# Sixteen wide products in a row, then the sixteen narrow ones of both weight slots

## The diff under test

In a group, slots 0 to n - 2 are taken in pairs: the eight wides of the first, the eight wides of the second, then the eight narrows of the first and the eight of the second. If an odd slot is left over, it goes wides and then narrows as before. The last slot keeps its order. What a slot waits for and what it signals is the same, but the narrows of a pair's first slot, and with them its `slot_used`, stand behind the wides (and the aside) of the second.

```diff
         def group(lin, i, g, x, ready, aside=None):
 
-            p0 = lin.ends[g] - lin.lens[g]
-            for s in range(lin.lens[g]):
-                r = (p0 + s) % RING
+            p0, n = lin.ends[g] - lin.lens[g], lin.lens[g]
+
+            def wide(s, c, t):
+                pe.matmul(ps[:, lin.bank(g, t), :], whi[:, (p0 + s) % RING, c * 512 + t * P:c * 512 + (t + 1) * P],
+                          x[:, 2 * s + c, :], start=s + c == 0, stop=False)
+
+            def narrow(s, c, t):
+                return pe.matmul(ps[:, lin.bank(g, t), 0:T], wlo[:, (p0 + s) % RING, c * 512 + t * P:c * 512 + (t + 1) * P],
+                                 x[:, 2 * s + c, 0:T], start=False, stop=False)
+
+            def narrows(s):
+                pe.wait_ge(lo_done, lin.slot(i, p0 + s) + 1 + RING)
+                for c in range(2):
+                    for t in range(4):
+                        ins = narrow(s, c, t)
+                ins.then_inc(slot_used, 1)
+
+            for s in range(n - 1):
                 if aside:
                     aside(g, s)
-                whole = s < lin.lens[g] - 1
-                pe.wait_ge(*((hi_done, lin.slot(i, p0 + s) + 1) if whole else (lo_done, lin.slot(i, p0 + s) + 1 + RING)))
+                pe.wait_ge(hi_done, lin.slot(i, p0 + s) + 1)
                 for c in range(2):
                     ...
                     for t in range(4):
                         ...
+                        wide(s, c, t)
+                if s % 2:
+                    narrows(s - 1)
+                    narrows(s)
+            if n % 2 == 0:
+                narrows(n - 2)
+            s = n - 1
+            if aside:
+                aside(g, s)
+            pe.wait_ge(lo_done, lin.slot(i, p0 + s) + 1 + RING)
+            for c in range(2):
+                if ready:
+                    pe.wait_ge(ready[0], ready[1] + 2 * s + c + 1)
+                for t in range(4):
+                    if c == 0:
+                        wide(s, c, t)
+                    ins = narrow(s, c, t)
+                    if c == 1:
+                        ins = pe.matmul(ps[:, lin.bank(g, t), :], whi[:, (p0 + s) % RING, 512 + t * P:512 + (t + 1) * P],
+                                        x[:, 2 * s + 1, :], start=False, stop=True)
+                        if t < 3:
+                            ins.then_inc(tile_done, 1)
+            ins.then_inc(slot_used, 1)
```

More of the change, by code:

```diff
@@ L2331, in group @@
                 for c in range(2):
-                    kc = 2 * s + c
-                    first, last = kc == 0, kc == 2 * lin.lens[g] - 1
                     if ready:
-                        pe.wait_ge(ready[0], ready[1] + kc + 1)
+                        pe.wait_ge(ready[0], ready[1] + 2 * s + c + 1)
                     for t in range(4):
-                        if first:
+                        if s + c == 0:
                             pe.wait_ge(evac_done, lin.tile(i, g, t) + 1)
[L2339 to L2355, removed]
+                        wide(s, c, t)
```

## The computation

```python
# first block
h = h + concat([rwkv7(p), sparse_attention(p)]) @ w_mix_out     # p = rms_norm(h) @ w_in
h = h + cross_attention(rms_norm(h), rms_norm(mem)) @ w_o        # w_q, w_kv
h = h + square(relu(rms_norm(h) @ w_up)) @ w_down
x = rms_norm(h)
# second block, m = silu(c) @ ada_w + ada_b
u, v = split(gelu(modulate(rmsnorm(x), m0, m1) @ a_w_in))
x = x + m2 * ((u * chunk_mix(rmsnorm(v))) @ a_w_out)
z = dwconv(modulate(rmsnorm(x), m3, m4) @ ffn_w_up)              # width 3, then silu(g) * v
x = x + m5 * ((silu(g) * v) @ ffn_w_down)
out = rmsnorm(x)
```

## Baseline

| | |
|---|---|
| Time, median of 3 runs | 2790.45 us (2786.98 to 2791.21) |
| Profiled execution | 2791.55 us, its span 2789.7 us |
| Mean granted TensorE clock, share of full | 0.983 |
| TensorE busy | 2693.5 us, 97% of the span |
| VectorE, ScalarE busy | 2020.2 us (72%), 1397.7 us (50%) |
| Read from memory | 567.57 MB, 204 GB/s over the span |

### Profiler output for the unedited kernel

How to read it: one execution, slowest core, us unless ns; L and a number is a source line. 1 busy time by engine, 2 the same in 40 slices (tenths; PEclk the granted TensorE clock), 3 DMA queues, 4 the chain that set the end, 5 groups by cost and what they waited for, 6 DMA issues and landing times.

```text
span 2789.7 us, 49025 instructions
## 1 busy us (share of the span) xinstructions
PE 2693.5 (97%) x17934; PEld 2332.9 (84%) x17934; DVE 2020.2 (72%) x3173; ACT 1397.7 (50%) x2217; POOL 185.5 (7%) x227
## 2 busy tenths in 40 slices
PE   9999988798899999999999999999999999999997
PEld 8878777687788888888877888888878888888886
DVE  5576576577888888888888666668887656775675
ACT  5444564555544444444445454445465545554554
POOL 4500000410100000000030000000100000000002
PEclk9999999999899999999999999999999999999998
DMA  6555300553578787777768865577745555555553
GB/s 216 166 162 174 99 4 3 181 193 126 192 276 294 274 294 268 288 283 280 279 219 305 290 227 166 188 248 287 243 160 192 193 191 186 188 190 188 181 189 135
DMA packets 157712, 573.35 MB, mean 206 GB/s; under 512 B 17984, under 2 KB 18272, under 8 KB 157120
## 3 DMA queue, kind: packets, MB, share of 16 engines
q1 hardware_dynamic: 154368, 562.11, 58.3%
q10 hardware_dynamic: 2064, 7.50, 0.7%
q0 software_dynamic: 1072, 0.89, 0.2%
HBM read 567.57 MB, written 2.10 MB: 204 GB/s over the span
## 4 chain that ended last, share of the span: by engine, by line
PE 87%; DVE 6%; POOL 3%; ACT 2%; issue 1%; DMA 0%; POOLq 0%; DVEq 0%; ACTq 0%; SPq 0%
PE ps L2341 46%; PE ps L2354 22%; PE ps L2343 3%; PE ps L2345 3%; PE ps L2374 2%; PE ps L2375 2%; PE ps L2376 2%; DVE wlo L2021 2%; POOL tab L288 1%; PE ps L1689 1%; POOL ssm L1777 0%; PE ps L1068 0%; DVE xn L2095 0%; DVE tt L2106 0%; ACT whi L1798 0%
## 5 line engine op out<-in xcount | busy, mean ns | idle before, releaser
L2021 DVE TENSOR_TENSOR wlo<-raw,whi 128x1024 fp32r<-128x1024 f32 x872 | 1061.3, 1230 | 384.8 <-ACT whi L1798 383.0
L1798 ACT ACTIVATE whi<-raw 128x1024 fp32r<-128x1024 f32 x872 | 907.1, 1054 | 568.5 <-PE ps L2354 486.7
L2341 PE MATMUL ps<-xn,whi 128*128 128x512 f32 x3540 | 924.0, 396 | 14.1 <-issue 5.1
L2341 PEld LDWEIGHTS ps<-xn,whi 128*128 128x128 f32 x3540 | 647.9, 190 | 137.1 <-issue 10.3
L2341 PE MATMUL ps<-act_in,whi 128*128 128x512 f32 x2444 | 635.4, 394 | 3.4 <-issue 2.1
L2341 PEld LDWEIGHTS ps<-act_in,whi 128*128 128x128 f32 x2444 | 446.0, 190 | 86.0 <-issue 2.2
L2354 PEld LDWEIGHTS ps<-xn,wlo 128*128 128x128 f32 x3304 | 454.0, 192 | 32.7
L2354 PE MATMUL ps<-xn,wlo 128*128 128x256 f32 x3304 | 463.6, 283 | 0.0
L1805 ACT ACTIVATE hl<-ps 128x256 f32<-128x256 f32 x416 | 155.2, 375 | 349.4 <-PE ps L2345 349.4
L2354 PEld LDWEIGHTS ps<-act_in,wlo 128*128 128x128 f32 x2264 | 309.7, 191 | 22.2
L2354 PE MATMUL ps<-act_in,wlo 128*128 128x256 f32 x2264 | 316.4, 283 | 0.0
(11 more groups left out here) (331 smaller groups left out, 2332.9 us busy)
## 6 DMA issues: line engine op xcount, KB each, us to landing
raw<-in_stream SPq DMA_DIRECT2D x872, 512.0 KB, 4.2
adaw<-in_ada SPq DMA_DIRECT2D x96, 512.0 KB, 5.7
adaq<-in_ada SPq DMA_DIRECT2D x96, 512.0 KB, 4.8
h<-in_xT SPq DMA_DIRECT2D x4, 512.0 KB, 7.3
memx<-in_memT ACTq DMA_DIRECT2D x1, 2048.0 KB, 9.4
out<-fin SPq DMA_DIRECT2D x4, 512.0 KB, 2.6
lwa<-in_lora ACTq DMA_DIRECT2D x1, 1536.0 KB, 8.3
wst<-in_wsT ACTq DMA_DIRECT2D x1, 1024.0 KB, 4.7
```

The costliest lines, as they stand in the source:

```text
L1798: act.activation(whi[:, r, :], raw[:, r, :], ACT.Copy).then_inc(hi_done, 1)
L2021: dve.tensor_tensor(wlo[:, r, :], raw[:, r, :], whi[:, r, :].bitcast(F32), ALU.subtract)\
L2341: pe.matmul(out, whi[:, r, w], x[:, kc, :], start=first, stop=False)
```

## On the chip

About level: a run takes 0.33% more time than it did.

The changed kernel took **2797.93 us** (median of 6 runs, 2795.80 to 2801.09) against 2788.86 us of the kernel before (6 runs): a ratio of 1.0033, 95% interval 1.0022 to 1.0043, so +9.1 us. The prediction said 2795.5 us, +5.0, in 2785 to 2803. Rows that answer to the earlier trace rows, from the page of after: busy time, the chain by engine, the high split.

The account below looks back on a forecast made before the run. TensorE, busy 97% of the span, was taken as the bound. Saving -5.0, w_in waits +7.2, mix_out +1.1, mlp +1.1, mixing +0.4, heads 0.2 gave +5.0 on the median 2790.45: 2795.5 us, range 2785 to 2803.

Parts of the forecast that it names:

- C: Rival: new waits in w_in bring half clock on TensorE; 2800.6 us with three of six places, 2805.7 with all; chance 0.14.
- Count and saving: All stages: 296 pairs each save 0.017 us by fewer changes between wide and narrow, -5.0 us, open from 0 to -7.4.
- rival B: The saving is absent, wides 9 to 16 of a run costing what the first eight do; 2800.5 us, chance 0.12.
- Waits of w_in: Slot 0's later return delays tile 3's evacuation, so TensorE waits longer in groups 4 to 11; +7.2 us, bounds 4 and 11.
- Group 3 and POOL: w_in group 3: ScalarE stands behind POOL's table anyway, so the late return costs 0, 1.8 us at most.
- POOL's queue is not passed: Listed among steps that cost nothing: the change was taken not to pass POOL's queue, at no cost.
- mix_out: Group 0: slot 2's later return delays the split ahead of the squares TensorE waits for; +1.1 us, bounds 0 and 1.8.
- mlp's last iteration: Groups 6 and 7: slot 5's wides come 0.98 us sooner and wait 0.5 each for the split; +1.1 us, bounds 0 and 4.
- Mixing: Mixing products at slot 3 of three groups come 0.95 us sooner, about when tile 3's addition ends; +0.4 us, bounds 0 and 2.
- D: Rival: the later return is hidden and only the saving is left; 2785.5 us, chance 0.14.
- E: Rival: return hidden and more gained, long runs getting still shorter or late waits shrinking; 2783 us, chance 0.08.
- Heads: Heads of w_in, mlp and ffn: second slot's chunks are ready in time; 0.2 us allowed for small shifts.

Follow-up runs that it names:

- e8: The changed kernel as it is, run once more beside the other runs: 2799.99 us, +10.8 against before.
- e12: The kernel before as it is, one more profiled execution for its trace: 2789.36 us.
- e3: The kernel before, its order kept; only slots 0, 2 and 4 are given back later, by the neighbour's last wide: 2801.67 us, +12.6 against before.
- e4: The changed kernel, with tile 3's evacuation moved into tile 2's step in w_in, ahead of the split waiting for slot 0: 2776.76 us, -12.3 against before.
- e9: The changed kernel, but in w_in slots 0 and 1 keep the order of before, other pairs kept: 2787.43 us, -1.9 against before.
- e2: The kernel before with pairs in w_in only, all other stages as before: 2805.15 us, +16.1 against before.
- e7: The changed kernel, with the order of before in groups 0 to 2 of w_in: 2798.17 us, +9.0 against before.
- e1: The changed kernel, but w_in keeps the order of before, pairs everywhere else: 2787.03 us, -2.0 against before.
- e11: The kernel before with pairs in groups 0 to 2 of w_in alone: 2790.43 us, +1.2 against before.
- e5: The kernel before, without pairs, with tile 3's evacuation moved into tile 2's step in w_in: 2780.47 us, -8.7 against before.
- e6: e4 with the order of before in groups 5 to 7 of mlp's last iteration and 1 to 3 of a_uo's first: 2773.80 us, -15.4 against before.
- e10: e4 with pairs shifted by one: slot 0 alone, then slots 1 and 2, 3 and 4, 5 and 6: 2783.67 us, -5.6 against before.

## Afterwards

### Why the prediction was near, and where it wasn't

The time fell into the range, and the sign agreed. It missed the likeliest time by 2.4 us (e8: 4.5), but the difference, which is what was worked out, by 4.1 (e8: 5.8): +9.1 and +10.8 for +5.0. The time came nearer by luck: with three more runs, the median of before fell from 2790.45 to 2788.86. C's 2800.6 lies as near, 2.7 us from the first time and 0.6 from e8's. Two profiles that stand as far apart as the medians, e12 (span 2787.5) and e8 (2796.5), give the account, in starts of groups, us:

| stretch | e8 - e12 |
|---|---|
| w_in, groups 0 to 2 | +0.2 |
| group 3 | +3.1 |
| groups 4 to 11 | +10.0 |
| mixers | -2.4 |
| mix_out to o | -0.1 |
| mlp | -0.3 |
| a_uo | +0.1 |
| ffn and tail | -1.7 |

Errors that cancel helped too: in groups 4 to 11 the sum lacked 3.3 us (it had 7.2 less 0.5 of saving), in group 3 it lacked 3.1, and in the mixers it lacked the -2.4.

- **Count and saving:** right. 0.020 us a pair, not 0.017: -5.9 instead of -5.0, and rival B is excluded. The Trainium skill, TensorE: Matmul & The Clock Gate, section Back-to-back issue gap, gives N/2.4 + 2.5 ns as the gap of an isolated matmul, 216 ns for 512 columns and 109 for 256, and says that in a stream of weight loads and matmuls both set the spacing, about 131 ns for 512 columns. Neither figure is met in the stream here: the steady wides and narrows are 227 and 120 ns apart, and the saving is a change of spacing with the order, at the same column counts.
- **Waits of w_in:** right in mechanism, places and size. Groups 4 and 11 1.85 (forecast 1.8 and 1.7), 5 to 7 1.85 - 1.10 = 0.75 each (0.7), 9 2.62 - 2.60 = 0 (0), 10 1.85 - 0.28 = 1.6 (1.6): 7.4 for 7.2. e3, e4 and e9 show it from three sides.
- **The clock: the step that failed.** "It decides where in between a new wait falls" was the right question, but I made its answer a rival (C, 2800.6) and left it out of the sum, which so stood at no half clock beyond before's. It came on top of the forecast's waits: 17.0 us of half clock in after, e2, e7 and e8 each, 20.4 in e3, 6.8 to 10.2 in before, e1, e9, e11 and e12, none or 3.4 in e4, e5, e6 and e10. In busy time that is 2.6 (e8 less e12) to 3.8 us net, the largest part of the 4.1 us by which the forecast was short. In which groups the clock falls differs between kernels (158 in after, 187 and 214 in e2), and some waits of 1.85 us bring no fall: that the late return brings the half clock is shown by e3, e4 and e9, which wait brings which stretch isn't.
- **Group 3 and POOL:** "POOL's queue is not passed" was true and not enough. The late return is absorbed behind the table, as forecast; but the table itself came 3.0 us later in e8 than in e12, 1.0 because POOL began later (42.45 against 41.41) and 2.0 on the way. The table's part recurs with the changed w_in (1.3 to 2.1 us in six profiles), so the 0 for group 3 was wrong; how the change delays the table isn't settled. The later begin doesn't hang on the kernel: it is 41.41 in after.
- **mix_out:** +1.1 forecast, +0.1 found. TensorE's wait of 4.37 is 4.27 in after: the squares had room for the late split. The lower bound, 0, held.
- **mlp's last iteration:** the step was right, its sizes too small: +0.7 in groups 6 and 7 each, +0.1 in 5, 1.5 for 1.1. Timeline of PE in after, group 6, slots 4 and 5:

```profile
1420.56 2.00 PE L2327 MATMUL ps<-act_in,whi 128*128 128x512 f32 x8
1422.98 1.19 PE L2327 MATMUL ps<-act_in,whi 128*128 128x512 f32 x4 [0.42 <-ACT whi L1798]
```

  Slot 5's wides are idle for 0.42 by the row, and begin 2.42 us behind slot 4's where 1.82 would do; the group lost 0.7. I had counted 0.5, the time by which the split came too late.
- **Mixing:** +0.37 in each of three groups, 1.1 for 0.4; e6 got both of these back.
- **Rivals D and E** (the return is hidden) are excluded by the waits. **Heads:** their +0.2 can't be told from the clock there.

### What to carry to other kernels

When a change gives a buffer back later, follow the first engine that waits for it to everything queued behind that wait: here one evacuation listed a step too late was most of what turned a 6 us gain into a 9 us loss, and moving it a step up was worth more than the change itself (8.7 us without pairs). Price a stall on TensorE with what the clock did behind stalls of that length in the same trace, as a term of the sum and not as an alternative; here that price holds only on the mean of several stalls. Every cut of an order also moves the asides between its pieces; cost these as well.

### What had not been expected of the hardware

- In groups 4 to 11 of w_in some of the waits of 1.85 and 2.6 us were followed by stretches at half clock, 17.0 us in all in each of four profiles: behind the same groups in after, e7 and e8, behind others in e2. With waits of 1.1 and two of 2.6 there were 6.8 to 10.2 us.
- One POOL instruction of 128x256 (L282) took 0.93 or 2.75 us, as VectorE's low splits fell; the chain of POOL's instructions up to the table took 63.2 to 65.5 us.
- Eight wides behind narrows took 1.840 us and eight wides behind wides 1.814; removing one change there and back is worth 0.020 us, the same in mlp, a_uo and ffn.
